# A gathered mixture of experts: 27 of 128 first keys computed densely, V gathered crosswise

**Trace summary.** How to read it: one execution, slowest core, us unless ns; L and a number is a source line. 1 busy time by engine, 2 the same in 40 slices (tenths; PEclk the granted TensorE clock), 3 DMA queues, 4 the chain that set the end, 5 groups by cost and what they waited for, 6 DMA issues and landing times. The chain is left out here.

```text
span 3578.6 us, 48388 instructions
## 1 busy us (share of the span) xinstructions
PE 3166.0 (88%) x19430; PEld 2380.5 (67%) x19430; DVE 2148.9 (60%) x3254; ACT 1133.4 (32%) x1839; POOL 731.4 (20%) x623
## 2 busy tenths in 40 slices
PE   8999889998787788888888779999997889998999
PEld 8984489997232244334433226998996789997889
DVE  5599865447556555555555545546886745666554
ACT  4383444342111111121111103333453344353453
POOL 0012100005455544444444451000000000000000
PEclk9999999999999999999999999999997889999999
DMA  6544344367999999999999995665440045644344
GB/s 231 182 154 135 130 130 160 112 241 302 420 420 420 420 419 419 419 420 419 419 420 419 420 420 197 194 199 164 130 142 30 3 130 173 176 137 142 118 130 165
DMA packets 172246, 884.13 MB, mean 247 GB/s; under 512 B 22800, under 2 KB 25360, under 8 KB 104960
## 3 DMA queue, kind: packets, MB, share of 16 engines
q0 software_dynamic: 75888, 546.87, 36.9%
q1 hardware_dynamic: 93456, 330.35, 27.8%
q10 hardware_dynamic: 2688, 3.90, 0.9%
HBM read 873.99 MB, written 7.05 MB: 246 GB/s over the span
## 5 line engine op out<-in xcount | busy, mean ns | idle before, releaser
L394 DVE TENSOR_TENSOR held_trailing<-weight_ring,held_leading 128x1024 fp32r<-128x1024 f32 x440 | 537.0, 1226 | 423.7 <-ACT held_leading L389 420.7
L389 ACT ACTIVATE held_leading<-weight_ring 128x1024 fp32r<-128x1024 f32 x440 | 463.9, 1058 | 714.2 <-PE lin_in_acc L560 204.5
L2447 PE MATMUL gather_banks<-one_store,gather_spread 128*128 128x512 f32 x1120 | 514.6, 604 | 148.4 <-DMA one_store<-in_peer_v,gather_index 148.4
L2602 DVE SCALAR_TENSOR_TENSOR one_store<-one_store,gather_inv_col,gather_hn 128x2048 f32<-128x2048 f32 x140 | 329.2, 2351 | 315.4 <-DMA one_store<-in_peer_u,gather_index 315.4
L2447 PE MATMUL gather_banks<-gather_expert_rows,gather_spread 128*128 128x512 f32 x896 | 412.5, 606 | 107.0 <-DMA gather_expert_rows<-in_peer_v,gather_index 107.0
L2447 PEld LDWEIGHTS gather_banks<-one_store,gather_spread 128*128 128x128 f32 x1120 | 205.0, 191 | 450.1 <-issue 409.2
L2602 DVE SCALAR_TENSOR_TENSOR gather_expert_rows<-gather_expert_rows,gather_inv_col,gather_hn 128x2048 f32<-128x2048 f32 x116 | 272.7, 2351 | 251.1 <-DMA gather_expert_rows<-in_peer_u,gather_index 251.1
L2447 PEld LDWEIGHTS gather_banks<-gather_expert_rows,gather_spread 128*128 128x128 f32 x896 | 164.8, 191 | 345.6 <-issue 315.1
L2378 POOL DMA_INDIRECT one_store<-in_peer_u,gather_index x140 | 223.5, 1597 | 425.2 <-PE gather_banks L2447 302.6
L2522 ACT ACTIVATE gather_spread<-consts,gather_coef 128x128 f32<-128x128 f32 x252 | 83.7, 392 | 658.7 <-DVE gather_coef L2540 466.5
L560 PE MATMUL lin_out_acc<-lin_out_parts,held_leading 128*128 128x256 f32 x1280 | 234.7, 286 | 12.3 <-DVE held_trailing L394 6.5
(11 more groups left out here) (723 smaller groups left out, 6250.4 us busy)
## 6 DMA issues: line engine op xcount, KB each, us to landing
weight_ring<-in_w_in SPq DMA_DIRECT2D x176, 512.0 KB, 3.5
weight_ring<-in_w_out SPq DMA_DIRECT2D x112, 512.0 KB, 3.6
weight_ring<-in_w_att SPq DMA_DIRECT2D x64, 512.0 KB, 4.2
weight_ring<-in_w_gate SPq DMA_DIRECT2D x40, 512.0 KB, 3.5
weight_ring<-in_w_key SPq DMA_DIRECT2D x32, 512.0 KB, 3.5
weight_ring<-in_w_value SPq DMA_DIRECT2D x32, 512.0 KB, 3.4
weight_ring<-in_w_query SPq DMA_DIRECT2D x32, 512.0 KB, 3.5
weight_ring<-in_w_o SPq DMA_DIRECT2D x32, 512.0 KB, 4.4
```

The costliest lines, as they stand in the source:

```text
L389: self.nc.scalar.activation(leading, x, ACT.Copy).then_inc(self.led, 1)
L394: return self.nc.vector.tensor_tensor(trailing, x, leading.bitcast(F32), ALU.subtract)
L2447: mm = nc.tensor.matmul(total[:, q], spread[:, turn_of[i] % spreads], row_at(n)[:, q * WIDE:(q + 1) * WIDE], start=pick == 0, stop=pick == ...
L2602: v.scalar_tensor_tensor(out=row_at(n), in0=row_at(n), scalar=inv[:, t:t + 1], in1=hn[:, t], op0=ALU.mult, op1=ALU.mult, accum_out=dots[:, ...
```

**Timings so far.**

| | before |
|---|---|
| time, median of 3 runs | 3581.76 us (3581.04 to 3584.54) |
| span of the profiled execution | 3578.6 us |
| PE busy | 3166.0 us (88%) |
| DVE busy | 2148.9 us (60%) |
| ACT busy | 1133.4 us (32%) |
| POOL busy | 731.4 us (20%) |
| DMA | 884.13 MB, mean 247 GB/s |
| indirect queue (q0) | 546.87 MB, 36.9% of the 16 engines' span |

**Reference program.**

```python
def peer(h, w_q, sub_keys, u_tab, v_tab):
    q = (h @ w_q).astype(F32).reshape(bsz, length, PEER_HEADS, 2, PEER_HALF)
    s = jnp.einsum("blhsk,hsnk->blhsn", q, sub_keys.astype(F32))
    s1, i1 = lax.top_k(s[..., 0, :], PEER_TOPK)
    s2, i2 = lax.top_k(s[..., 1, :], PEER_TOPK)
    cand_s = (s1[..., :, None] + s2[..., None, :]).reshape(...)
    cand_i = (i1[..., :, None] * PEER_KEYS + i2[..., None, :]).reshape(...)
    top_s, pos = lax.top_k(cand_s, PEER_TOPK)
    idx = jnp.take_along_axis(cand_i, pos, axis=-1)
    g = jax.nn.softmax(top_s, axis=-1)
    ...
    def block(args):
        xt, it, gt = args
        u = jnp.take(u_tab, it, axis=0)
        act = jax.nn.gelu(jnp.einsum("td,tkd->tk", xt, u))
        v = jnp.take(v_tab, it, axis=0)
        return jnp.einsum("tk,tkd->td", gt * act, v)
```

**Change tried.** The experts of the last 27 first keys (27 x 128) are computed for all 256 tokens: 27 plain 1 MB tiles of U, transposed on the host, and 27 of V are loaded by SyncE's queue into the same ring. Gates are built from the picks by one-hot products. The gathers skip indices of those keys by a bounds check (only the first use of each slot has none), and the gathered path weighs those picks with zero. A V gather now holds the rows of four picks for each of 32 tokens, and its product has 32 stationary columns; four gathers, one for each quarter of the tokens, are multiplied together and free their slots together. The lag from U to V is 20 steps. The choice of experts is run through in the first 96 steps, and the memory's products are moved to steps 220 to 252.

```diff
+DENSE = 27
+KEPT = PEER_KEYS - DENSE
+QUARTER = P // 4
...
-    per, lag, slots, spreads = 8, 12, ROW_SLOTS, 8
+    slots, lag = ROW_SLOTS, TOPK + 4
-    order = [x for n in range(total_picks + lag) for x in (("u", n), ("v", n - lag)) if 0 <= x[1] < total_picks]
+    first_at = {4 + 3 * j: j for j in range(DENSE)}
+    second_at = {140 + 66 * j // DENSE: j for j in range(DENSE)}
+    for step in range(steps):
+        order += [("u", step)] if step < total_picks else []
+        order += [("d", first_at[step])] if step in first_at else []
+        order += [("e", second_at[step])] if step in second_at else []
+        order += [("v", step - lag)] if step >= lag else []
...
+        def slot_comes_free(eng, n):
+            if kind_before == "u":
+                eng.wait_ge(dotted, i_before + 1)
+            elif kind_before == "d":
+                eng.wait_ge(dense_made, i_before + 1)
+            elif kind_before == "e":
+                eng.wait_ge(dense_used, i_before + 1)
+            else:
+                eng.wait_ge(added, i_before // 4 + 1)
...
+                for j in range(DENSE):
+                    slot_comes_free(sp, at["d", j])
+                    load_tile(sp, at["d", j])
...
-                    nc.gpsimd.indirect_dma_start(row_at(n), None, a["peer_u" if kind == "u" else "peer_v"],
-                                                 bass.IndirectOffsetOnAxis(ap=index[:, t, pick:pick + 1], axis=0)
-                                                 ).then_inc(landed[slot_of[n]], 16)
+                    if kind == "v":
+                        pick = pick // TOPK * TOPK + pick % 4 * 4 + pick % TOPK // 4
+                    rows = bass.IndirectOffsetOnAxis(ap=(index if kind == "u" else crossed)[:, t, pick:pick + 1], axis=0)
+                        ins = nc.gpsimd.indirect_dma_start(row_at(n), None, table, rows, bounds_check=KEPT * P - 1, oob_is_err=False)
...
+                def multiply_first(j):
+                    for c in range(DC):
+                        mm = nc.tensor.matmul(dense_sums, row_at(n)[:, c * P:(c + 1) * P], mem[:, c], start=c == 0,
+                                              stop=c == DC - 1, skip_group_check=True)
...
+                def multiply_second(j):
+                    for t in range(TILES):
+                        for q in range(4):
+                            mm = nc.tensor.matmul(banks[:, 4 * t + q], dense[:, j, t * P:(t + 1) * P], row_at(n)[:, q * WIDE:(q + 1) * WIDE],
+                                                  start=t == 1 and j == 0, stop=t == 0 and j == DENSE - 1, skip_group_check=True)
...
+                def add_rows(g):
+                    unit, u = divmod(g, 4)
+                    t = g * 4 // PICKS
+                    pe.wait_ge(spread_made, unit + 1)
+                    for j in range(4):
+                        lands(pe, at["v", 4 * g + j])
+                    for q in range(4):
+                        for j in range(4):
+                            mm = nc.tensor.matmul(banks[QUARTER * j:QUARTER * j + QUARTER, 4 * t + q], spread[:, unit % 2, 4 * j + u],
+                                                  row_at(at["v", 4 * g + j])[:, q * WIDE:(q + 1) * WIDE], start=g == 0,
+                                                  stop=g == groups - 1, skip_group_check=True)
+                    if g < groups - 1:
+                        mm.then_inc(added, 1)
```

More of the change, by code:

```diff
@@ L2284, in search @@
         dve.wait_ge(step, at_row)
-        counted(v.tensor_reduce(first[:], hit_a, AX.X, ALU.add))
+        counted(v.tensor_reduce(first, hit_a, AX.X, ALU.add))
         dve.wait_ge(step, at_col)
[L2287 to L2290, removed]
+        then(v.tensor_reduce(second, hit_b, AX.X, ALU.add))
+        then(v.scalar_tensor_tensor(out=number, in0=first, scalar=float(PEER_KEYS), in1=second, op0=ALU.mult, op1=ALU.add))
+        v.tensor_copy(self.index[:, t, mine], number).then_inc(self.picked, 1)
+        yield
     def finish(self, dve, u):
@@ new lines, with __init__, turn, copy @@
+class GatesOfExperts:
+    TOKENS = 8
+    GROUPS = SEQ // TOKENS
+    def __init__(self, k, s, choice, act, banks, hot, weighed, turned, bank):
+        self.k, self.choice, self.act, self.banks, self.bank = k, choice, act, banks, bank
+        self.hot, self.weighed, self.turned = hot, weighed, turned
+        self.gate_turned, self.gate_copied, self.built, self.gated, self.applied, self.gate_step = (
+            s.sem(f"gates_{x}") for x in ("turned", "copied", "built", "gated", "applied", "step"))
+    def turn(self, pe, t):
+        c = self.choice
+        pe.wait_ge(c.finished, PEER_HEADS * (t + 1))
+        for n, x in enumerate((*c.place_of, c.weight)):
+            mm = self.k.nc.tensor.transpose(self.bank[:, n * P:(n + 1) * P], x[:, t], self.k.const("ident"))
+        mm.then_inc(self.gate_turned, 1)
+    def copy(self, act, t):
+        act.wait_ge(self.gate_turned, t + 1)
+        self.k.nc.scalar.activation(self.turned[t], self.bank[:, 0:3 * P], ACT.Copy).then_inc(self.gate_copied, 1)
+    def build(self, dve, g):
+        k, v, n = self.k, self.k.nc.vector, self.TOKENS
+        t, at = divmod(g * n, P)
+        first, second, weight = (self.turned[t][:, x * P + at:x * P + at + n] for x in range(3))
+        spread = lambda x, width: x.unsqueeze(2).to_broadcast([P, n, width])
+        count = k.const("time")
+        dve.wait_ge(self.gate_copied, t + 1)
+        if g >= 2:
+            dve.wait_ge(self.gated, g - 1)
+        v.tensor_tensor(self.hot[:, g % 2], count[:, 0:PEER_KEYS].unsqueeze(1).to_broadcast([P, n, PEER_KEYS]),
+                        spread(second, PEER_KEYS), ALU.is_equal)
+        here = self.weighed[:, g % 2]
+        v.tensor_tensor(here, count[:, KEPT:PEER_KEYS].unsqueeze(1).to_broadcast([P, n, DENSE]), spread(first, DENSE),
+                        ALU.is_equal).then_inc(self.gate_step, 1)
+        dve.wait_ge(self.gate_step, g + 1)
+        v.tensor_tensor(here, here, spread(weight, DENSE), ALU.mult).then_inc(self.built, 1)
+    def place(self, g):
+        return self.banks[:, (g // 2) % 2].rearrange("p (t j) -> p t j", j=QUARTER)
+    def on_tensor(self, pe, g):
+        pe.wait_ge(self.built, g + 1)
+        if g % 2 == 0 and g >= 4:
+            pe.wait_ge(self.applied, g // 2 - 1)
+        for n in range(self.TOKENS):
+            mm = self.k.nc.tensor.matmul(self.place(g)[:, (g % 2) * self.TOKENS + n, 0:DENSE], self.hot[:, g % 2, n],
+                                         self.weighed[:, g % 2, n], start=True, stop=True, skip_group_check=True)
+        mm.then_inc(self.gated, 1)
+    def apply(self, dve, pair):
+        dve.wait_ge(self.gated, 2 * pair + 2)
+        n = 2 * self.TOKENS
+        here = self.act[:, :, pair * n:(pair + 1) * n]
+        gates = self.place(2 * pair)[:, :, 0:DENSE].rearrange("p t j -> p j t")
+        self.k.nc.vector.tensor_tensor(here, here, gates, ALU.mult).then_inc(self.applied, 1)
@@ L2302, in gathered_experts @@
 def gathered_experts(k, ring, query, keys, mem, store, onward):
     nc, a = k.nc, k.args
[L2309 removed]
+    slots, lag = ROW_SLOTS, TOPK + 4
     total_picks = TILES * PICKS
[L2311 to L2312 removed]
+    units, groups = total_picks // TOPK, total_picks // 4
+    steps = total_picks + lag
+    first_at = {4 + 3 * j: j for j in range(DENSE)}
@@ L2320, in gathered_experts @@
     slot_of = [early[n] if n < len(early) else around[(n - len(early)) % slots] for n in range(len(order))]
-    uses, last_use, before_it, use_of = [0] * slots, [None] * slots, [], []
+    last_use, before_it, use_of = [None] * slots, [], []
+    gathers, tiles = [0] * slots, [0] * slots
     for n, b in enumerate(slot_of):
         before_it.append(last_use[b])
-        uses[b], last_use[b] = uses[b] + 1, n
+        last_use[b] = n
+        uses = tiles if order[n][0] in "de" else gathers
+        uses[b] += 1
         use_of.append(uses[b])
+    spread_by_tensor, turned_at = 7, (84, 100)
+    cross_at = lambda u: 6 * u + (4 if u == 8 else 1)
     with Stage(nc, "gather") as s:
@@ L2328, in gathered_experts @@
         total, scoring, working = banks[:, 0:4], banks[:, 4:6], banks[:, 6:8]
-        more, hn, inv = s.sb("expert_rows", [P, slots - 5, DM]), s.sb("hn", [P, TILES, DM]), s.sb("inv_col", [P, TILES])
+        dense_sums, crossings = working[:, 0, 0:SEQ], working[:, 1, 3 * P:4 * P].rearrange("p (b n) -> p b n", b=2)
+        more, hn, inv = s.sb("expert_rows", [P, slots - 5, DM]), s.sb("hn", [P, DM]), s.sb("inv_col", [P, TILES])
+        product, inv_row = s.sb("product", [P, DM]), s.sb("inv_row", [P, SEQ])
@@ L2338, in gathered_experts @@
-        carry_sum = memory.sq[:, 0:8].rearrange("p c f -> p (c f)")
-        choice = ChooseExperts(k, s, queries, keys, scoring, index, weight, inv)
+        choice = ChooseExperts(k, s, queries, keys, scoring, index, (first, second), weight, kept, inv)
+        narrow = [choice.flat[:, n].rearrange("p a f -> p (a f)") for n in range(2)] + [
```

(127 more changed lines are left out.)

373 lines of the change are left out of this document (193 added, 180 removed).

**Estimate beforehand.** DMA engines bound the expert stage; steps of about 1,490 us against 1,340, less some 40 us at beginning and end, sum to +110 us: 3,690 us, 8 in 10 between 3,480 and 3,830, slower 0.59.

**After the run.** Change in run time: +11.8%.

The changed kernel takes 4003.95 us (median of 4 runs, 3991.19 to 4009.30) against 3581.4 us, a ratio of 1.1177 (95% interval 1.1158 to 1.1197). It is 422 us slower. The profiled execution spans 4002.9 us.

The account below looks back on a forecast made before the run.

Parts of the forecast that it names:

- The ring of nine slots: Expert stage: expected to cost more than the byte saving gains, with only two gathers, or one beside a tile, in flight.
- four slots coming free together: In the ring, four V slots free only after the fourth block lands and 16 products, 3.7 us side by side, are done.
- sometimes: Expert stage: TensorE's dense products would sometimes be ahead of a V group; no separate size given.
- the size of the hole: DMA gap per V group: 2.5 us in each 15.8 us without tiles, some 5 us in 19 with them.
- 3.7 us of products: A group's 16 V products on TensorE, taking 3.7 us if four run side by side.
- issue and start: After a group's slots come free, issuing and starting new gathers takes about 3 us more, by estimate.
- two gathers of 2.0 us in flight: While a V group is multiplied, only two gathers, 2.0 us each, or one beside a tile, still keep DMA busy.
- skipped rows to save 270 us: Expert stage gathers: 27 of 128 keys drop 21% of gathered bytes, worth 270 us, if first keys are picked evenly.
- 4.6 to 4.9: Time in us of a step without tiles, for 131 steps; about 6.1 with tiles, for 145 steps.
- TensorE's dense products: Plain-tile products for the 27 keys on TensorE in the expert stage: some 380 us added.
- The 32-column products: V products on TensorE must overlap in four column groups, 3.7 us a gather otherwise, or TensorE becomes the bound.
- The strongest other way: Expert stage: small holes, quick restarts and full overlap, so bytes decide: 3,470 us; faster by over 0.2% had chance 0.38.

**Why the prediction was right in direction and wrong in size.**

The prediction said slower, 3,690 us, with a range from 3,480 to 3,830. The kernel took 4,004 us, 422 us over before instead of the 110 forecast.

**The main cause was named rightly.** The ring of nine slots runs dry. Since U and V gathers alternate in it, the four V blocks of a group span seven or eight entries, and while TensorE waits for the fourth and multiplies the group only two more gathers are in flight. The DMA engines, full at 420 GB/s before, fall to a busy share of 0.61 to 0.72. What shows it is one line: with the four V gathers put next to each other in the ring, and nothing else changed, the kernel took 3689.2 us instead of 4004, 315 of the 422 us. With the dense work left out the kernel took 3822.9 us in the alternating order and 3530.5 us with the V gathers in a row.

The prediction put the fault on four slots coming free together. That is right only where gathers stand without tiles or gates. With each V block multiplied and freed singly, in the alternating order, the kernel took 3886.0 us: steps with gathers alone fell from 5.97 and 5.76 us to 4.80 and 4.44, but steps beside tiles stayed at 6.6 to 6.8 us and those beside gates at 7.4. There the V products stand in TensorE's queue behind a dense or gate product that waits for VectorE. In one cycle of the changed kernel TensorE waited 13.8 us for VectorE and worked 9.1 us on a dense product before it began a group, and the DMA engines moved nothing from then until it was done (share 0.00 over 4 us). The prediction had this only as "sometimes".

**The step that failed is the size of the hole.** The prediction gave 2.5 us to a group without tiles: 3.7 us of products and 3 us for issue and start, less what two gathers of 2.0 us in flight cover (by these terms 2.7). In the four stretches of 2 us from 1726 us on the engines are busy for 0.33, 0.01, 0.00 and 0.51 of the time, so 6.3 us are lost there, not 2.5. Two terms were mis-sized:

- The products of this group took 6.1 us, not 3.7. TensorE had been idle for 20.6 us, and its granted clock had fallen to 0.50 (1.2 GHz). Over the stage 44 of the 64 groups took 4.9 to 6.6 us, and only 20, all of them beside tiles, took the 3.6 us of the full clock.
- The two gathers covered only about 2.5 us after the fourth landing, not 4.0. That part of their bytes had moved by then is the likely reason.

The term for issue and start held: 2.4 us passed from the last product to the first new bytes, after which the engines came up over some 2 us (share 0.51, 0.83). How much of the loss the low clock makes no run shows. Products put in to keep TensorE busy (in 25 groups, with the dense work left out) made the groups 3.6 us long but began them later, and the kernel took 3852.0 us against 3822.9.

A smaller term was off too. The prediction took skipped rows to save 270 us, at 420 GB/s. Skipping alone, put into the kernel before, made it 186 us faster (3392.2 us), and its DMA engines, at a share of 0.99, moved 391 GB/s. At that rate the eight gathers of a group (0.83 MB each) take about 17 us by my estimate, not the 15.8 forecast. With the hole of 6.3 us that makes 5.8 us a step, and 5.76 to 5.97 were measured.

So a step with gathers alone took 5.76 to 5.97 us, not 4.6 to 4.9; without any dense work it was 6.02 us. From step 20 on that is about 1.15 us times 106 steps without tiles, 122 us, and 0.65 us times 130 steps with tiles (6.7 to 6.8 us instead of 6.1), 85 us: 207 of the 312 us that were missed.

On the restart, the Trainium skill, page "DMA: Bandwidth & Descriptors", section "Anatomy of one DMA — SWDGE (gpsimd) path", puts a fixed cost of about 2.0 us on a DMA issued by GpSimd, most of it completion. That part lies behind the last byte and not ahead of the first, so the gap before the new bytes does not test it: from GpSimd's issue (1731.39 us) to the first new bytes (about 1733 us) there are 1.6 us, the issue of 0.98 us among them.

**Two stretches were not priced apart.** With the gates a step took 7.65 us, against 6.03 us without the dense part: 1.6 us times 41 steps, 66 us more. TensorE and VectorE hand over to each other 32 times in these steps, and TensorE waits 137 us for VectorE to build the one-hot factors of the gates. The products for memory, moved from 128 steps into 32, bring their weights with them, and a step there took 7.30 us, 1.3 us over the 6.0 of plain gathers, 42 us in 32 steps; without the dense part it was 7.34. With the 207 us these two make 315 us, about the part that was missed. TensorE's dense products took 454 us, not 380, and the gates' 102 us more that were not in the sum. Most of the extra time of both stretches hangs on the same order of gathers: with the V gathers in a row the gates' steps took 5.32 us and memory's 5.71 us.

**What held.** The bytes fell by 21.2%, and skipped rows are really saved. The 32-column products do run side by side: four gathers took 3.6 us at the full clock, where one alone took 3.7 us before, and multiplied one after another four of them took 8.9 us. The Trainium skill, page "TensorEngine Tiling (Array Packing)", section "Overview", gives up to 4 times for a dimension of at most 32 columns; by that rule the trace agrees. The dense part cost 181 us (4004 against 3822.9, or 159 us with the V gathers in a row), against 135 us for its bytes alone.

**The strongest other way**, that transfers restart quickly and bytes alone decide (3,470 us), did not come; even with the four V gathers in a row the DMA share stayed at 0.85 to 0.90 and the time 108 us above the 3581.4 us of before. That rest is not taken apart fully: 159 us of it are the dense part, against 186 us that skipping alone saves, and what remains is in the crosswise arrangement, lag, memory's new place and smaller holes together.

**What to carry to other kernels.**

When several buffers of a ring are freed by one event, count what is still in flight between the landing of the last of them and the first new bytes. Group members that lie next to each other in the ring leave the rest of the ring in flight; members that alternate with another stream leave almost nothing: here two gathers. Freeing the buffers singly helps only if the engine that frees them is not held by other work in its own queue: here it closed most of the holes where gathers stood alone and almost none beside tiles. Fewer bytes do not help a queue that runs dry, and an engine that idles because of it may then work at half its clock, as TensorE did in 44 of 64 groups.

**What was not expected of the hardware.**

- Gathers that skip a fifth of their rows keep the DMA engines busy (share 0.99) at 391 GB/s instead of 420: 21% fewer bytes took 14% off the time between the first and the last dot product (1123 us instead of 1307).
- After waits of 10 to 20 us TensorE's granted clock stood at 0.50, and a burst of V products that began there took 4.9 to 6.6 us, against 3.6 us for the same 32 records at the full clock. Over 1000 to 1600 us the mean clock of the kernel without dense work was 0.61.
- Filling such a wait with idle products made the burst fast and the kernel slower, since the fillers themselves began at the low clock (42 records in 12.03 us).
